# Delta-rule scan: ScalarE multiplies the state by its decay, VectorE adds the product in one instruction, ScalarE copies outputs once per two chunks

## The chip, the core and the metric

The kernel runs on one core of a Trainium2 chip. The metric is the device time of one execution in microseconds (us). Three runs of the kernel before took 1014.36, 1018.92 and 1019.56 us; the median is 1018.92 us. PE is TensorE (matrix products; PEld its weight loads), DVE is VectorE, ACT is ScalarE, POOL is GpSimd, SP is SyncE, which here only starts transfers. All data is float32.

## The reference

Two decoder layers. Layer 1 has 12 gated delta-rule heads of width 128 beside attention heads. For each head the 256 tokens are cut into four chunks of 64, and the state, a 128x128 matrix, is carried from chunk to chunk:

```python
def step(state, xs):
    u_c, w_c, q_c, k_c, a_c, gl = xs
    v_new = u_c - jnp.einsum('bhcd,bhde->bhce', w_c, state)
    o = jnp.einsum('bhcd,bhde->bhce', q_c, state) + jnp.einsum('bhcs,bhse->bhce', a_c, v_new)
    state = state * jnp.exp(gl)[..., None, None] + jnp.einsum('bhcd,bhce->bhde', k_c, v_new)
    return state, o
```

The output `o` is then normalized by its root mean square over the head's 128 columns, multiplied by a gain and by silu(z), concatenated with the attention's output, and projected. A convolutional feed-forward layer follows. Only the loop above and the normalization right behind it are touched by the change.

## The kernel before

The five engines run five instruction streams, written out by hand in the order in which they run; semaphores (`wait_ge`, `then_inc`) tie them together. Almost all of the program is matrix products of streamed weights: ACT rounds half a weight unit (`w_hi`), DVE takes the rest (`w_lo`), PE multiplies three ways, and SP loads units ahead.

The scan is on lines 1107 to 1172 (PE), 1646 to 1658 (ACT) and 2298 to 2357 (DVE). It goes through 12 steps, chunk by chunk and in each chunk three groups of four heads: `SCAN`, line 446, so step n is chunk c = n // 3 and group g = n % 3. The two 64-row halves of a tile belong to the even and the odd chunk of a pair (`row_half`).

PE in round n:
- `states(n)`: the state products, K·S into bank 0 and Q·S into one of three output banks (`SCAN_O[n % 3]`); only from chunk 1 on. It waits per head for `c_state` and, from step 6 on, for `c_o` (line 1115), the count of output copies, since the output bank is used again.
- `update(n - 2)`: the update product K^T·v_new into bank 6 or 7, after `c_vnew`.
- `solve_and_read(n - 1, n - 2)`: the solve of step n-1 (the inverse times `resid`) mixed, head by head, with the read of step n-2 (`attn_t` times `v_new`), which completes the output bank of step n-2. In a round where the two belong to different chunks, both write the same half of the rows.

DVE in round n: `values(n - 2)` makes `v_new` from the solve and beta; `residual(n)` makes `resid` from K·S; `states(n - 2)` makes the new state from the update product (a copy in chunk 0; later, for each head, state times decay plus product, line 2328). `mean_squares(0)` and `inverse_roots(0)`, for the first 128 tokens' normalization, stand in rounds 9 and 11.

ACT, for each step: wait until the read is done (`c_o_mm`), four squares with a row sum (`o_sq`), then a copy of the half bank into `o_tok`, which counts `c_o`. A square root for the first 128 tokens stands before step 9 (`root(0)`).

After the scan DVE scales `o_tok`, PE turns it (`OUT_STEPS`, line 1173), DVE multiplies by gain and silu(z), ACT rounds, DVE takes the rest, and the output projection `out1` begins among these steps. SP waits for the last output copy (line 556) before it loads `ada_out1`, whose place in memory is that of the scan's keys and values.

Of the kernel before, what the change touches and what calls it, by code (L numbers as in the profile page):

```python
# [16 lines left out]
ACT = mybir.ActivationFunctionType  # L17
ALU = mybir.AluOpType
# [3 lines left out]
P = 128  # L22
# [6 lines left out]
GH, GD, GC = 12, 128, 64  # L29
# [98 lines left out]
def build(nc, w_dram, ada_dram, x_dram, prm_dram, row_dram, cst_dram, bucket_dram, rel_dram, scratch, out_dram):  # L128
    with ExitStack() as ctx:
# [119 lines left out]
        k_junk = sb("k_junk", [P, 4, GD], at=at_hi)  # L249

        resid = sb("resid", [P, 2, 2, 4, GD], at=at_hi)
        v_new = sb("v_new", [P, 2, 3, 4, GD], at=at_lo)
        o_tok = sb("o_tok", [P, NB, GH, GD], at=extra)
        o_sq = sb("o_sq", [P, 3, 4, GD], at=at_hi + 8 * KB)
# [7 lines left out]
        def C(name, a=0, n=None, p0=0, p1=P):  # L262
# [16 lines left out]
        w_rounded, w_split, w_used = sem("w_rounded"), sem("w_split"), sem("w_used")  # L279
        ada_rows_mm, ada_copied = sem("ada_rows_mm"), sem("ada_copied")  # L280
        ada_terms, ada_added, mods_read = sem("ada_terms"), sem("ada_added"), sem("mods_read")
        act_step, dve_step = sem("act_step"), sem("dve_step")
        prm_turned, prm_ready, c_ready = (sem(n) for n in ("prm_turned", "prm_ready", "c_ready"))
        vec_mm, vec_copied = sem("vec_mm"), sem("vec_copied")
        gain_made, g_spread, g_copied = (sem(n) for n in ("gain_made", "g_spread", "g_copied"))
# [30 lines left out]
        c_ks_mm, c_resid, c_tr_mm, c_vnew, c_o_mm, c_o, c_u_mm, c_state = (  # L316
            sem(n) for n in ("scan_ks_mm", "scan_resid", "scan_tr_mm", "scan_vnew", "scan_o_mm", "scan_o", "scan_u_mm", "scan_state"))
# [133 lines left out]
        def _(sp):  # L451
# [101 lines left out]
            for m in (78, 79):  # L553
                load_ada(m)
            stream(n_q1 + 8, n_out1 + 6)
            sp.wait_ge(c_o, 12)
            for m in range(80, 86):
                load_ada(m)
            stream(n_out1 + 6, n_out1 + 9)
# [17 lines left out]
        def _(pe):  # L577
# [500 lines left out]
            def gdn():  # L1078
# [28 lines left out]
                def states(n):  # L1107

                    c, g = SCAN[n]
                    if not c:  # L1110
                        return
                    if n >= 4:
                        pe.wait_ge(c_resid, n)
                    if n >= 6:
                        pe.wait_ge(c_o, n - 5)
                    for q in range(4):
                        h = 4 * g + q
                        pe.wait_ge(c_state, 4 * (3 * (c - 1) + g) + (q + 1 if c > 1 else 4))
                        last = mm(BANKS[0][row_half(c), q * GD:q * GD + GD], conv1[:, 12 + h, c * GC:c * GC + GC], state[:, h])
                        mm(SCAN_O[n % 3][row_half(c + 1), q * GD:q * GD + GD], conv1[:, h, c * GC:c * GC + GC], state[:, h], q == 0, False)  # L1120
                    last.then_inc(c_ks_mm, 1)

                def update(n):

                    c, g = SCAN[n]
                    pe.wait_ge(c_vnew, n + 1)
                    if c == 3:
                        return
                    if n >= 2:
                        pe.wait_ge(c_state, 4 * n - 4)  # L1130
                    for q in range(4):
                        for e in range(2):
                            last = mm(BANKS[6 + n % 2][row_half(e), q * GD:q * GD + GD], k_tok[:, c // 2, 4 * g + q, e * GC:e * GC + GC], v_new[:, c % 2, g, q])
                    last.then_inc(c_u_mm, 1)
# [37 lines left out]
                        solve_and_read(n - 1, n - 2)  # L1172
                for n, (g, b) in enumerate(OUT_STEPS):
                    pe.wait_ge(o_scaled, n + 1)
                    pe.wait_ge(*((o_mixed, n - 2) if n >= 3 else (c_o, 10 + n)))
                    for q in range(4):
                        last = mm(PB[1 + n % 3][:, q * P:q * P + P], o_tok[:, b, 4 * g + q], C("ident", GC, P))
                    last.then_inc(o_turned, 1)
                    if n in OUT_BETWEEN:
                        accumulate(2, (OUT_BETWEEN.index(n),))  # L1180
# [89 lines left out]

        @block.scalar
        def _(act):
            chain = [0]

            def link(ins):

                chain[0] += 1
                ins.then_inc(act_step, 1)
                act.wait_ge(act_step, chain[0])

            def ada_copy(i):

                act.wait_ge(ada_rows_mm, i + 1)
# [329 lines left out]
            def gdn():  # L1613
                flat = lambda ap: ap.rearrange("p a b -> p (a b)")

                stream("z1", z_to_silu, some=(4,))
                act.wait_ge(zeroed, 5)
                act.wait_ge(b_solved, 1)
                for q in range(2):
                    r = slice(32 * q, 32 * q + 32)  # L1620
                    act.activation(block_rows[r, :, q], block_inv[r], ACT.Copy).then_inc(b_moved, 1)
                for q in range(2):
                    r = slice(32 * q, 32 * q + 32)
                    act.activation(block_cols[r, :, q], block_inv[r].rearrange("p j r c -> p j c r"), ACT.Copy).then_inc(b_moved, 1)
                stream("z1", z_to_silu, some=(5,))
                for u, bank in enumerate(BLOCK_BANKS[0:4]):
                    act.wait_ge(b_mm, u + 2)
                    act.activation(block_dst(inv, u), block_src(bank), ACT.Copy).then_inc(b_moved, 1)
                stream("z1", z_to_silu, some=(6,))
                for lv in range(LEVELS):  # L1630
                    for m in range(3):
                        s8 = slice(8 * m, 8 * m + 8)
                        act.wait_ge(i_y_mm, 3 * lv + m + 1)
                        act.activation(flat(step_y[:, s8]), BANKS[m][:, :], ACT.Copy).then_inc(i_y, 1)
                    for m in range(3):
                        if (lv, m) in Z_WITH:
                            stream("z1", z_to_silu, some=(Z_WITH[lv, m],))
                stream("z1", z_to_silu, some=(11,))

                def root(b):  # L1640

                    act.wait_ge(o_ms, b + 1)
                    act.activation(S("o_rms", 12 * b, 12), S("o_rms", 12 * b, 12), ACT.Sqrt).then_inc(o_root, 1)

                act.activation(M("root_table", 0, 1), EPS, ACT.Sqrt)
                for n, (c, g) in enumerate(SCAN):
                    b, r, bank = c // 2, row_half(c + 1), SCAN_O[n % 3]
                    if n == 9:
                        root(0)
                    act.wait_ge(c_o_mm, n + 1)  # L1650
                    if n >= 6:
                        act.wait_ge(o_sqd, 4 * n - 20)
                    for q in range(4):
                        act.activation(o_sq[r, g, q], bank[r, q * GD:q * GD + GD], ACT.Square,
                                       accum_out=S("o_rms", b * GH + 4 * g + q, 1, r.start, r.stop)).then_inc(o_sqd, 1)
                    act.activation(o_tok[r, b, 4 * g:4 * g + 4], bank[r, :].rearrange("p (a d) -> p a d", a=4),
                                   ACT.Copy).then_inc(c_o, 1)
                root(1)
                for n, (g, b) in enumerate(OUT_STEPS):
                    if n in (2, 3):  # L1660
# [87 lines left out]
        def _(dve):  # L1748
# [516 lines left out]
            def gdn():  # L2265
# [51 lines left out]
                def states(n):  # L2317
                    c, g = SCAN[n]
                    if c == 3:
                        return  # L2320
                    b, j = c // 2, c % 2
                    dve.wait_ge(c_u_mm, n + 1)
                    if c == 0:
                        dve.tensor_copy(state[:, 4 * g:4 * g + 4], BANKS[6 + n % 2][:, :].rearrange("p (a d) -> p a d", a=4)).then_inc(c_state, 4)
                        return
                    for q in range(4):
                        h = 4 * g + q
                        dve.scalar_tensor_tensor(state[:, h], state[:, h], S(f"tot{j}", b * GH + h, 1),  # L2328
                                                        BANKS[6 + n % 2][:, q * GD:q * GD + GD], ALU.mult, ALU.add).then_inc(c_state, 1)

                dve.wait_ge(g_tot, 2)
                dve.wait_ge(zeroed, 6)
# [3 lines left out]
                stream("z1", some=(11,))  # L2336
                def mean_squares(b):

                    dve.wait_ge(o_sqd, 24 * b + 24)
                    dve.scalar_tensor_tensor(S("o_rms", 12 * b, 12), S("o_rms", 12 * b, 12), 1.0 / GD, S("o_eps", 12 * b, 12),  # L2340
                                             ALU.mult, ALU.add).then_inc(o_ms, 1)

                def inverse_roots(b):

                    dve.wait_ge(o_root, b + 1)
                    link(dve.reciprocal(S("o_inv", 12 * b, 12), S("o_rms", 12 * b, 12)))
                    dve.wait_ge(c_o, 6 * b + 6)

                for n in range(2, len(SCAN) + 2):
                    values(n - 2)  # L2350
# [227 lines left out]
```

## Time and profile before

| what | value |
|---|---|
| median of three runs | 1018.92 us |
| the profiled execution | 1018.59 us |
| its span | 1016.8 us |
| mean granted TensorE clock | 0.99 |
| PE busy | 970.4 us, 95% |
| DVE busy | 776.5 us, 76% |
| ACT busy | 616.0 us, 61% |
| scan, first resid copy to last output copy | 718.27 to 757.85 us |

The span is the time from the first to the last recorded instruction; 1.8 us of the execution lie around it. The busy time of an engine is an average over stages. What bounds a stage is read from its own rows: a row of a timeline has the start, the duration, the engine, the line and the operation, and in square brackets how long the engine was idle before it and which operation released it. Instructions that directly follow one another are merged into one row (x4), whose duration goes from the first start to the last end; they overlap by a little. PE's matrix products of 128x128 float32 stand in the trace as two records each. The granted clock is 1.00 at 2.4 GHz and 0.5 at 1.2 GHz.

### The profile page before, as it was taken

To read this page: it belongs to the slowest core of one execution; us is meant where nothing else is said; L and a number is where in the kernel's file an instruction comes from. 1 tells how busy PE (TensorE), PEld (TensorE's weight loads), DVE (VectorE), ACT (ScalarE), POOL (GpSimd) and SP (SyncE) were. 2 spreads that over 40 slices of the span, in tenths; PEclk is the share of its full clock that TensorE was granted. 3 is DMA by queue.
4 is the path that set the end of the run, shared out by engine and by line. 5 is a ranking of instruction groups with operands and counts; after the bars stand their busy time and mean duration, and the time that the engine had idled before them with its cause. 6 is when DMAs were issued, how large, how long until landed. Compare 5 with 4: busy or idle time off the path is not lost.

```text
span 1016.8 us, 24681 instructions
## 1 busy us (share of the span) xinstructions
PE 970.4 (95%) x8661; PEld 896.3 (88%) x8661; DVE 776.5 (76%) x1650; ACT 616.0 (61%) x1396; POOL 18.3 (2%) x18
## 2 busy tenths in 40 slices
PE   4999999989999999999999989999999999999997
PEld 3999987767899999888999979889887899999786
DVE  1688546677778888988788889886779988888855
ACT  2666667675766666437666676754464576666444
POOL 0000000000000000000000000113000000000000
PEclk8999999989999999999999999999999999999999
DMA  9857683627665666784577645233217756666562
GB/s 341 304 175 231 230 331 126 244 105 267 225 214 183 186 185 180 287 320 124 156 244 223 204 152 170 74 97 93 64 51 263 277 159 183 186 184 178 175 193 97
DMA packets 55829, 195.29 MB, mean 192 GB/s; under 512 B 6179, under 2 KB 8355, under 8 KB 55628
## 3 DMA queue, kind: packets, MB, share of 16 engines
q1 hardware_dynamic: 55756, 194.30, 58.0%
q8 instruction: 48, 0.79, 0.3%
q14 instruction: 25, 0.20, 0.1%
HBM read 193.20 MB, written 1.07 MB: 191 GB/s over the span
## 4 chain that ended last, share of the span: by engine, by line
PE 82%; DVE 9%; ACT 3%; DMA 3%; issue 2%; SPq 1%; DVEq 0%; ACTq 0%
PE proj L579 56%; PE acc L579 24%; DVE w_lo L1765 2%; DMA raw<-in_w_stream 2%; DMA ada_long<-in_ada_stream 1%; ACT w_hi L1298 1%; DVE ada_sum L1780 1%; DVE yn L1936 0%; SPq L469 0%; DVE y_mix L2166 0%; DVE x L1943 0%; DVE conv L1841 0%; DVE state L2328 0%; DVE ada_pairs L1780 0%; DVE v_new L2314 0%
## 5 line engine op out<-in xcount | busy, mean ns | idle before, releaser
L1765 DVE TENSOR_TENSOR w_lo<-raw,w_hi 128x512 fp32r<-128x512 f32 x522 | 354.3, 685 | 74.5 <-ACT w_hi L1298 73.0
L1298 ACT ACTIVATE w_hi<-raw 128x512 fp32r<-128x512 f32 x522 | 323.0, 624 | 127.6 <-PE acc L579 103.2
L579 PE MATMUL proj<-h_hi,w_hi 128*128 128x256 f32 x1384 | 396.0, 286 | 3.9 <-DVE conv L1841 1.4
L579 PE MATMUL proj<-h_hi,w_lo 128*128 128x256 f32 x1384 | 392.9, 284 | 0.0
L579 PE MATMUL proj<-h_lo,w_hi 128*128 128x256 f32 x1384 | 392.9, 284 | 0.0
L579 PEld LDWEIGHTS proj<-h_hi,w_hi 128*128 128x128 f32 x1384 | 266.9, 193 | 7.6 <-issue 2.2
L579 PEld LDWEIGHTS proj<-h_lo,w_hi 128*128 128x128 f32 x1384 | 266.9, 193 | 0.0
L579 PEld LDWEIGHTS proj<-h_hi,w_lo 128*128 128x128 f32 x1384 | 266.9, 193 | 0.0
L579 PE MATMUL acc<-w_hi,a_hi 128*128 128x512 f32 x304 | 121.7, 400 | 2.4 <-DVE w_lo L1765 1.2
L579 PE MATMUL acc<-w_lo,a_hi 128*128 128x512 f32 x304 | 118.6, 390 | 0.0
L579 PE MATMUL acc<-w_hi,a_lo 128*128 128x512 f32 x304 | 118.5, 390 | 0.0
L1841 DVE SCALAR_TENSOR_TENSOR conv<-proj,prm,conv 128x255 f32 (+1 forms) x168 | 80.0, 477 | 28.1 <-ACT conv L1344 28.1
L579 PEld LDWEIGHTS acc<-w_hi,a_hi 128*128 128x128 f32 x304 | 57.1, 188 | 16.5 <-issue 4.0
L579 PEld LDWEIGHTS acc<-w_lo,a_hi 128*128 128x128 f32 x304 | 57.1, 188 | 12.4
L579 PEld LDWEIGHTS acc<-w_hi,a_lo 128*128 128x128 f32 x304 | 57.2, 188 | 10.9
L1841 DVE SCALAR_TENSOR_TENSOR yg<-proj,prm,yg 128x255 f32<-128x255 f32 x88 | 42.1, 479 | 24.3 <-ACT yg L1361 24.2
L1344 ACT ACTIVATE conv<-proj,prm 128x256 f32 (+1 forms) x56 | 28.3, 506 | 52.8 <-PE proj L579 52.8
L1841 DVE SCALAR_TENSOR_TENSOR yv<-proj,prm,yv 128x255 f32<-128x255 f32 x88 | 42.1, 478 | 18.1 <-ACT yv L1361 18.1
L1361 ACT ACTIVATE yg<-proj,prm 128x256 f32<-128x256 f32 x44 | 24.8, 564 | 43.2 <-PE proj L579 43.2
L1361 ACT ACTIVATE yv<-proj,prm 128x256 f32<-128x256 f32 x44 | 24.8, 564 | 38.3 <-PE proj L579 38.3
L1780 DVE SCALAR_TENSOR_TENSOR ada_sum<-ada_long,c_cols,ada_sum 128x512 f32<-128x512 f32 (+1 forms) x49 | 32.7, 668 | 0.2
L1349 ACT ACTIVATE conv<-conv (+1 forms) x56 | 22.8, 407 | 4.0 <-DVE conv L1841 4.0
(333 smaller groups left out, 1193.6 us busy)
## 6 DMA issues: line engine op xcount, KB each, us to landing
raw<-in_w_stream SPq DMA_DIRECT2D x264, 512.0 KB, 3.6
ada_long<-in_ada_stream SPq DMA_DIRECT2D x40, 512.0 KB, 7.1
ada_first<-in_ada_stream SPq DMA_DIRECT2D x24, 512.0 KB, 5.1
ada_out<-in_ada_stream SPq DMA_DIRECT2D x12, 512.0 KB, 4.8
ada_mid<-in_ada_stream SPq DMA_DIRECT2D x8, 512.0 KB, 6.5
ada_ssd<-in_ada_stream SPq DMA_DIRECT2D x8, 512.0 KB, 5.0
ada_ssd<-in_ada_stream SPq DMA_DIRECT2D x8, 256.0 KB, 12.0
bias<-bias_scratch SPq DMA_DIRECT2D x2, 1024.0 KB, 6.1
```

What stands on the lines that cost most here:

```text
L579: return pe.matmul(out, a, b, start=start, stop=stop, skip_group_check=True)
L1298: act.activation(hi, src, ACT.Copy).then_inc(w_rounded, 1)
L1344: act.activation(dst[:, ds(k, 1), :], one(ps), ACT.Identity, bias=b, scale=w).then_inc(conv_first, 1)
L1349: act.activation(dst[:, ds(k, 1), :], dst[:, ds(k, 1), :], ACT.Silu).then_inc(conv_done, 1)
L1361: act.activation((yv if half else yg)[:, s], ps, ACT.Identity, bias=b, scale=w).then_inc(up_first, 1)
L1765: dve.tensor_tensor(lo, src, hi.bitcast(F32), ALU.subtract).then_inc(w_split, 1)
L1780: dve.scalar_tensor_tensor(dst, w, c_, dst, ALU.mult, ALU.add).then_inc(ada_terms, 1)
L1841: dve.scalar_tensor_tensor(dst(slice(s, SEQ)), ps(slice(0, SEQ - s)), w(width - 1 - s), dst(slice(s, SEQ)), ALU.mult, ALU.add).then_inc(do ...
```

## The change

What it does, in six parts:

- A new tile `decayed` of [128, 12, 128] is placed at 66 KB of the arena, where `off` of the inverse was.
- ACT writes `decayed[h] = state[h] * tot[h]` for each head, in steps of chunks 0 and 1, when the state of this step is there (`c_state`), and counts a new semaphore `c_decayed`, once a step.
- DVE's state update of chunks 1 and 2 is one addition of `decayed` and the bank's 512 columns, after `c_u_mm` and `c_decayed`. `c_state` counts steps instead of heads, and PE's state products wait for the state of all four heads at once.
- ACT copies an output bank only in odd chunks, all 128 rows (two chunks) together, and then squares from `o_tok`. `c_o` counts up to 6 instead of 12, the squares up to 24 instead of 48.
- PE's wait for `c_o` stands in steps 6 to 8 only, with the same number n - 5; the waits of SP, of the turning products and of DVE on these counts are adapted.
- An unused helper of ACT (`link`) goes.

```diff
-            sp.wait_ge(c_o, 12)
+            sp.wait_ge(c_o, 6)
...
-                    if n >= 6:
+                    if 6 <= n < 9:
                         pe.wait_ge(c_o, n - 5)
+                    pe.wait_ge(c_state, n - 2)
                     for q in range(4):
                         h = 4 * g + q
-                        pe.wait_ge(c_state, 4 * (3 * (c - 1) + g) + (q + 1 if c > 1 else 4))
...
-                    pe.wait_ge(*((o_mixed, n - 2) if n >= 3 else (c_o, 10 + n)))
+                    pe.wait_ge(*((o_mixed, n - 2) if n >= 3 else (c_o, 4 + n)))
...
                 for n, (c, g) in enumerate(SCAN):
-                    b, r, bank = c // 2, row_half(c + 1), SCAN_O[n % 3]
+                    b, bank = c // 2, SCAN_O[n % 3]
+                    if c < 2:
+                        act.wait_ge(c_state, n + 1)
+                        for q in range(4):
+                            h = 4 * g + q
+                            last = act.activation(decayed[:, h], state[:, h], ACT.Copy,
+                                                  scale=S(f"tot{(c + 1) % 2}", (c + 1) // 2 * GH + h, 1))
+                        last.then_inc(c_decayed, 1)
+                    if c % 2 == 0:
+                        continue
                     if n == 9:
                         root(0)
                     act.wait_ge(c_o_mm, n + 1)
-                    if n >= 6:
-                        act.wait_ge(o_sqd, 4 * n - 20)
+                    act.activation(o_tok[:, b, 4 * g:4 * g + 4], bank[:, :].rearrange("p (a d) -> p a d", a=4),
+                                   ACT.Copy).then_inc(c_o, 1)
+                    act.wait_ge(c_o, 3 * b + g + 1)
+                    if b:
+                        act.wait_ge(o_sqd, 4 * g + 4)
                     for q in range(4):
-                        act.activation(o_sq[r, g, q], bank[r, q * GD:q * GD + GD], ACT.Square,
-                                       accum_out=S("o_rms", b * GH + 4 * g + q, 1, r.start, r.stop)).then_inc(o_sqd, 1)
-                    act.activation(o_tok[r, b, 4 * g:4 * g + 4], bank[r, :].rearrange("p (a d) -> p a d", a=4),
-                                   ACT.Copy).then_inc(c_o, 1)
+                        act.activation(o_sq[:, g, q], o_tok[:, b, 4 * g + q], ACT.Square,
+                                       accum_out=S("o_rms", b * GH + 4 * g + q, 1)).then_inc(o_sqd, 1)
...
                     if c == 0:
-                        dve.tensor_copy(state[:, 4 * g:4 * g + 4], BANKS[6 + n % 2][:, :].rearrange("p (a d) -> p a d", a=4)).then_inc(c_state, 4)
+                        dve.tensor_copy(state[:, heads], added).then_inc(c_state, 1)
                         return
-                    for q in range(4):
-                        h = 4 * g + q
-                        dve.scalar_tensor_tensor(state[:, h], state[:, h], S(f"tot{j}", b * GH + h, 1),
-                                                        BANKS[6 + n % 2][:, q * GD:q * GD + GD], ALU.mult, ALU.add).then_inc(c_state, 1)
+                    dve.wait_ge(c_decayed, n - 2)
+                    dve.tensor_tensor(state[:, heads], decayed[:, heads], added, ALU.add).then_inc(c_state, 1)
```

Three places in the order of the instructions. The first is ACT from the square root's table load to the outputs of steps 3 and 4. Before, the scan begins there with the outputs of steps 0 to 2 (`scan_o_mm` is the semaphore `c_o_mm`):

```order
L1645 ACT_TABLE_LOAD
L1645 ACTIVATE small<-cst 128x1
L1654 ACTIVATE o_sq,small<-proj 64x128 [waits scan_o_mm]
L1654 ACTIVATE o_sq,small<-proj 64x128 x3
L1656 ACTIVATE o_tok<-proj 64x512
L1654 ACTIVATE o_sq,small<-proj 64x128 [waits scan_o_mm]
L1654 ACTIVATE o_sq,small<-proj 64x128 x3
L1656 ACTIVATE o_tok<-proj 64x512
```

In the changed kernel three groups of decays stand there, and from step 3 on decays, copy and squares of a step follow one another (`scan_state` is `c_state`, `scan_o` is `c_o`). These are the rows from step 2 on:

```order
L1645 ACTIVATE decayed<-state,small 128x128 [waits scan_state]
L1645 ACTIVATE decayed<-state,small 128x128 x3
L1645 ACTIVATE decayed<-state,small 128x128 [waits scan_state]
L1645 ACTIVATE decayed<-state,small 128x128 x3
L1653 ACTIVATE o_tok<-proj 128x512 [waits scan_o_mm]
L1659 ACTIVATE o_sq,small<-o_tok 128x128 [waits scan_o]
L1659 ACTIVATE o_sq,small<-o_tok 128x128 x3
L1645 ACTIVATE decayed<-state,small 128x128 [waits scan_state]
L1645 ACTIVATE decayed<-state,small 128x128 x3
L1653 ACTIVATE o_tok<-proj 128x512 [waits scan_o_mm]
```

The copy has moved before the squares and behind the decays of its own step; the outputs of chunk 0 are gone from here and are part of the copies of steps 3 to 5.

The second place is DVE from step 3's state to step 4's. Before:

```order
L2307 TENSOR_TENSOR resid<-v_tok,proj 64x512 [waits scan_ks_mm]
L2328 SCALAR_TENSOR_TENSOR state<-state,small,acc 128x128 [waits scan_u_mm]
L2328 SCALAR_TENSOR_TENSOR state<-state,small,acc 128x128 x3
L2314 TENSOR_TENSOR v_new<-acc,small 64x512 [waits scan_tr_mm]
L2307 TENSOR_TENSOR resid<-v_tok,proj 64x512 [waits scan_ks_mm]
```

The changed kernel, at the same place:

```order
L2310 TENSOR_TENSOR resid<-v_tok,proj 64x512 [waits scan_ks_mm]
L2330 TENSOR_TENSOR state<-decayed,acc 128x512 [waits scan_decayed,scan_u_mm]
L2317 TENSOR_TENSOR v_new<-acc,small 64x512 [waits scan_tr_mm]
L2310 TENSOR_TENSOR resid<-v_tok,proj 64x512 [waits scan_ks_mm]
L2330 TENSOR_TENSOR state<-decayed,acc 128x512 [waits scan_decayed,scan_u_mm]
```

Four instructions have become one, with one more wait; the order of the rest is the same.

The third place is PE at the state products of step 6 and the update product behind them. Before:

```order
L579 MATMUL proj<-state,conv_73 64x128 [waits scan_state,scan_o,scan_resid]
L579 MATMUL proj<-state,conv_73 64x128
L579 MATMUL proj<-state,conv_73 64x128 [waits scan_state]
L579 MATMUL proj<-state,conv_73 64x128
L579 MATMUL proj<-state,conv_73 64x128 [waits scan_state]
L579 MATMUL proj<-state,conv_73 64x128
L579 MATMUL proj<-state,conv_73 64x128 [waits scan_state]
L579 MATMUL proj<-state,conv_73 64x128
L579 MATMUL acc<-v_new,k_tok 64x128 [waits scan_state,scan_vnew]
```

The changed kernel, at the same place:

```order
L580 MATMUL acc<-resid,inv_t 64x128
L580 MATMUL proj<-v_new,attn_t 64x128
L580 MATMUL proj<-state,conv_73 64x128 [waits scan_state,scan_o,scan_resid]
L580 MATMUL proj<-state,conv_73 64x128 x7
L580 MATMUL acc<-v_new,k_tok 64x128 [waits scan_state,scan_vnew]
```

The waits for single heads are gone; the wait for `c_o` stands where it stood, and the read above it (`proj<-v_new,attn_t`) is that of step 4, one round behind the read of step 3.

## Rows read from the trace of the kernel before

**Rows 1.** The page: its span, and the chain that ended last by engine.

```profile
span 1016.8 us, 24681 instructions
...
PE 82%; DVE 9%; ACT 3%; DMA 3%; issue 2%; SPq 1%; DVEq 0%; ACTq 0%
```

**Rows 2.** Stretches: length, busy PE, PEld, DVE, ACT, POOL; PEclk, DMA, GB/s.

```profile
732.00:751.00 19.00, 18.36 (x294) 17.40 (x291) 14.90 (x38) 9.88 (x56) 0.00 (x0) 1.00 0.01 3
...
773.00:815.00 42.00, 41.58 (x193) 32.98 (x194) 40.83 (x88) 20.04 (x40) 0.00 (x0) 1.00 0.78 272
```

**Rows 3.** Timeline of PE in the scan: start, duration, line, operation, idle before.

```profile
732.29 0.32 PE L579 MATMUL acc<-v_new,k_tok 128*64 128x128 f32 x1
...
734.09 1.13 PE L579 MATMUL proj<-state,conv 128*64 128x128 f32 x16
735.41 1.09 PE L579 MATMUL acc<-v_new,k_tok 128*64 128x128 f32 x16 [0.20 <-DVE v_new L2314]
...
737.21 1.04 PE L579 MATMUL proj<-state,conv 128*64 128x128 f32 x16
738.46 1.09 PE L579 MATMUL acc<-v_new,k_tok 128*64 128x128 f32 x16 [0.20 <-DVE v_new L2314]
...
740.92 0.32 PE L579 MATMUL proj<-state,conv 128*64 128x128 f32 x1
...
741.86 0.32 PE L579 MATMUL acc<-v_new,k_tok 128*64 128x128 f32 x1
...
743.66 1.13 PE L579 MATMUL proj<-state,conv 128*64 128x128 f32 x16
744.87 1.09 PE L579 MATMUL acc<-v_new,k_tok 128*64 128x128 f32 x16
```

**Rows 4.** Timeline of DVE: a subtraction in the inverse, and the scan.

```profile
715.80 0.69 DVE L2291 TENSOR_TENSOR inv_t<-inv_t,proj 128x512 f32<-128x512 f32 x1 [1.79 <-PE proj L579]
...
733.51 1.12 DVE L2328 SCALAR_TENSOR_TENSOR state<-state,small,acc 128x128 f32<-128x128 f32 x4 [0.18 <-PE acc L579]
734.67 0.69 DVE L2314 TENSOR_TENSOR v_new<-acc,small 64x512 f32<-64x512 f32 x1
...
736.56 1.12 DVE L2328 SCALAR_TENSOR_TENSOR state<-state,small,acc 128x128 f32<-128x128 f32 x4 [0.49 <-PE acc L579]
...
752.62 0.23 DVE L2346 RECIPROCAL small<-small 128x12 f32<-128x12 f32 x1 [0.31 <-ACT small L1643]
```

**Rows 5.** Timeline of ACT: the SSD stage, and outputs of steps 4 and 5.

```profile
199.45 1.13 ACT L1553 ACTIVATE lmat<-acc,small 128x128 f32<-128x128 f32 x4
200.44 0.62 ACT L1559 ACTIVATE cexp<-acc 128x512 f32<-128x512 f32 x1
...
737.46 0.27 ACT L1654 ACTIVATE o_sq<-proj 64x128 f32<-64x128 f32 x1 [1.31 <-PE proj L579]
...
741.33 0.27 ACT L1654 ACTIVATE o_sq<-proj 64x128 f32<-64x128 f32 x1 [2.27 <-PE proj L579]
```

**Rows 6.** Groups of ACT's instructions by form: count, busy us, mean ns, idle before.

```profile
L1467 ACT ACTIVATE scores<-scores,small 128x128 f32<-128x128 f32 x16 | 6.2, 389 | 0.0
L1286 ACT ACTIVATE ada_rows<-proj 128x128 f32<-128x128 f32 x11 | 2.9, 279 | 16.4 <-PE proj L579 16.4
L1460 ACT ACTIVATE att_v<-proj 128x512 f32<-128x512 f32 x2 | 1.1, 587 | 0.0
```

**Rows 7.** A pause of PE and the stretches after it; a stretch with another pause.

```profile
608.75 1.23 PE L1006 MATMUL acc<-cst,conv 128*128 128x128 f32 x8 [1.72 <-issue]
...
610.00:612.00 2.00, 2.00 (x12) 2.00 (x12) 2.00 (x5) 1.70 (x13) 0.00 (x0) 0.51 0.99 406
612.00:614.00 2.00, 2.00 (x13) 2.00 (x13) 1.96 (x5) 0.63 (x1) 0.00 (x0) 0.64 0.98 385
...
720.00:724.00 4.00, 2.46 (x30) 2.12 (x30) 3.36 (x7) 2.39 (x4) 0.00 (x0) 1.00 0.41 117
```

**Rows 8.** Waits of SP's queue: us in total, times, longest.

```profile
SPq L469 <- ACT o_tok L1656: 35.1, 1, 35.1
```

More of the change, by code:

```diff
@@ L251, in build @@
         resid = sb("resid", [P, 2, 2, 4, GD], at=at_hi)
+        decayed = sb("decayed", [P, GH, GD], at=arena + 66 * KB)
         v_new = sb("v_new", [P, 2, 3, 4, GD], at=at_lo)
@@ L281, in build @@
         ada_terms, ada_added, mods_read = sem("ada_terms"), sem("ada_added"), sem("mods_read")
-        act_step, dve_step = sem("act_step"), sem("dve_step")
+        dve_step = sem("dve_step")
         prm_turned, prm_ready, c_ready = (sem(n) for n in ("prm_turned", "prm_ready", "c_ready"))
@@ L315, in build @@
         g_scaled = sem("gdn_scaled")
-        c_ks_mm, c_resid, c_tr_mm, c_vnew, c_o_mm, c_o, c_u_mm, c_state = (
-            sem(n) for n in ("scan_ks_mm", "scan_resid", "scan_tr_mm", "scan_vnew", "scan_o_mm", "scan_o", "scan_u_mm", "scan_state"))
+        c_ks_mm, c_resid, c_tr_mm, c_vnew, c_o_mm, c_o, c_u_mm, c_state, c_decayed = (
+            sem(n) for n in ("scan_ks_mm", "scan_resid", "scan_tr_mm", "scan_vnew", "scan_o_mm", "scan_o", "scan_u_mm", "scan_state", "scan_decayed"))
         o_ms = sem("o_ms")
@@ L1129, in update @@
                     if n >= 2:
-                        pe.wait_ge(c_state, 4 * n - 4)
+                        pe.wait_ge(c_state, n - 1)
                     for q in range(4):
@@ L1272, in _ @@
         def _(act):
[L1273 to L1279, printed above, removed]
             def ada_copy(i):
@@ L2320, in states @@
                         return
-                    b, j = c // 2, c % 2
+                    heads, added = slice(4 * g, 4 * g + 4), BANKS[6 + n % 2][:, :].rearrange("p (a d) -> p a d", a=4)
                     dve.wait_ge(c_u_mm, n + 1)
                     if c == 0:
-                        dve.tensor_copy(state[:, 4 * g:4 * g + 4], BANKS[6 + n % 2][:, :].rearrange("p (a d) -> p a d", a=4)).then_inc(c_state, 4)
+                        dve.tensor_copy(state[:, heads], added).then_inc(c_state, 1)
                         return
-                    for q in range(4):
-                        h = 4 * g + q
-                        dve.scalar_tensor_tensor(state[:, h], state[:, h], S(f"tot{j}", b * GH + h, 1),
-                                                        BANKS[6 + n % 2][:, q * GD:q * GD + GD], ALU.mult, ALU.add).then_inc(c_state, 1)
+                    dve.wait_ge(c_decayed, n - 2)
+                    dve.tensor_tensor(state[:, heads], decayed[:, heads], added, ALU.add).then_inc(c_state, 1)
                 dve.wait_ge(g_tot, 2)
@@ L2337, in mean_squares @@
                 def mean_squares(b):
-                    dve.wait_ge(o_sqd, 24 * b + 24)
+                    dve.wait_ge(o_sqd, 12 * b + 12)
                     dve.scalar_tensor_tensor(S("o_rms", 12 * b, 12), S("o_rms", 12 * b, 12), 1.0 / GD, S("o_eps", 12 * b, 12),
@@ L2346, in inverse_roots @@
                     link(dve.reciprocal(S("o_inv", 12 * b, 12), S("o_rms", 12 * b, 12)))
-                    dve.wait_ge(c_o, 6 * b + 6)
+                    dve.wait_ge(c_o, 3 * b + 3)
                 for n in range(2, len(SCAN) + 2):
```

## The prediction

> **What bounds the kernel now.** I read the page's span and chain first: one execution of 1018.59 us, of which 1016.8 us are the span, and a chain that runs 82% through PE and 9% through DVE [rows 1]. So a change counts only by how much later or earlier PE gets through the scan. Then the stretches: in the middle of the scan PE is busy 18.36 of 19 us at full clock, and in the output projection behind it PE is busy 41.58 and DVE 40.83 of 42 us [rows 2]. PE has hardly any idle time for the change to give back. Last, the timelines of PE, DVE and ACT through the scan [rows 3 to 5].
>
> I number a step by n = 3c + g (chunk c, head group g). On PE a round is: state products of step n (K·S and Q·S), update product of n-2, then solve of n-1 mixed with the read of n-2. The state products of steps 6, 7, 8 start at 734.09, 737.21 and 740.92, the update products of steps 3, 4, 5 before them at 732.29, 735.41 and 738.46 [rows 3]. So the gap from an update product to the next state products is 1.80, 1.80 and 2.46 us. These three gaps decide the case. From state products to the next update product PE needs 0.94 us where nothing is late (740.92 to 741.86). It takes 1.32, 1.25 and 1.21 us at 734.09, 737.21 and 743.66, because v_new is late: DVE writes the state from 733.51 to 734.63, v_new only after it at 734.67, and PE starts at 735.41 [rows 3, 4]. That is the wait the change goes for: 0.38, 0.31 and 0.27 us, and once more about 0.27 in the next step of the same kind.
>
> **Part by part: the DVE add.** Four SCALAR_TENSOR_TENSOR of 128x128 (1.12 us together) become one add of 128x512 with one operand in PSUM, as the inverse's subtraction at 715.80: 0.69 us [rows 4]. v_new starts 0.43 us earlier. All four waits go: -(0.38 + 0.31 + 0.27 + 0.27) = -1.23 us. What is late next is PE's state products themselves: they used to start after the first head's state, and now wait for all four. The add starts 1.15 us after the update product (735.41 to 736.56), lasts 0.69, and a hand-over takes 0.05 (v_new ends 735.36, PE starts 735.41): 1.89 us instead of 1.80. In chunk 3's first two steps this costs 0.09 each, +0.18 us. In chunk 2 it disappears in the larger term below.
>
> **The decays on ACT.** 24 multiplications of 128x128 with a column as scale. The nearest row is the SSD stage's Relu of 128x128 with a column as bias: four take 1.13 us, and the next instruction starts 0.99 us after the first [rows 5]. I take 0.99. Low end: a 128x128 copy without a column takes 279 ns, 0.09 less than 0.37, so 0.62. High end: four at 389 ns (128x128 from SBUF with a column) without overlap, 1.56 [rows 6]. The decays of chunk 0 cost nothing: ACT has lost its output work there, and DVE needs them three steps later. Those of chunk 1 are on the path, because of what stands behind them.
>
> **The output copies.** In the kernel before, ACT copied a half bank after each step. Step 6's wait for c_o >= 1 was for step 0's copy, long done. Now c_o counts only the odd chunks' copies, and the wait was kept: step 6 needs the copy of step 3, step 7 of 4, step 8 of 5. Each of these banks gets its last product (the read of n-3) in the very round before. And on ACT the copy stands behind the four decays of the same step, which wait for DVE's add. So the path is: update product of n-3, add, four decays, copy, state products of n. The copy is 128x512: 0.59 us [rows 6].
>
> Step 6: the add runs 733.51 to 734.20; hand-over 0.05; decays 0.99; copy 0.59; hand-over 0.05: 735.88 instead of 734.09, +1.79 us. Step 7, from the update product: 1.15 + 0.69 + 0.05 + 0.99 + 0.59 + 0.05 = 3.52 us instead of 1.80, +1.72. Step 8: the same 3.52 instead of 2.46, +1.06; here the read reaches ACT 2.87 us after the update product (738.46 to 741.33 [rows 3, 5]), just when the decays are through (2.88), so cheaper decays would gain nothing. Sum: +4.57 us. Step 9 and later have no such wait. Cover for the first two, were the decays not ahead, is thin too: the read reaches ACT 2.05 us after its update product (735.41 to 737.46).
>
> The Trainium skill (TensorE: Matmul & The Clock Gate, "Architectural detail: the array is 16× 32×32, not 1× 128×128") says that ScalarE and VectorE work their queues strictly first in, first out. That speaks against this change: by it the copy can't pass the decays, and the sum below stands; were it otherwise the copies would wait for the reads alone (2.05 + 0.64 us twice and 2.87 + 0.64 once, +2.83 over the gaps of before), and the sum would be about +1.5 us. No row here shows ACT overtaking.
>
> **The end of the scan.** DVE's reciprocal at 752.62 had waited 0.31 us for ACT's square root, which stood behind nine output rounds [rows 4]. ACT now reaches the root early: -0.31 us. The squares moved from PSUM halves to o_tok of 128 partitions halve in number, and nothing waits for them but mean_squares, which comes later. In chunk 3 ACT copies before it squares, so the turning of o_tok doesn't wait more. SP's wait, now for c_o >= 6 and 35.1 us long before [rows 8], ends with step 11's copy, which now stands before that step's squares and not behind them: it moves later by less than PE does, so its loads have no less time.
>
> **Sum:** -1.23 + 0.18 + 4.57 - 0.31 = +3.2 us. Against the profiled execution 1018.59 that is 1021.8. The median of the three runs is 1018.92, 0.3 above it, so I forecast 1022.1 us. With the decays' two ends: at 0.62 steps 6 and 7 get 0.37 cheaper each, +2.5; at 1.56 all three get 0.57 dearer, +4.9. A copy with the scale column may be either, so both ends stay: 1021.4 to 1023.8. Nothing behind takes the delay back: the chain in the output projection begins with DVE work behind the scan's last step.
>
> **Rivals.** First, not slower: only the intended part happens. If the copies were done when PE asks, -1.23 - 0.31 and the whole-state waits of four steps (0.09 each, +0.36) remain: -1.2 us, 1017.7. For it: the PE waits on v_new are really there. Against: the copy would have to be done 1.80 us after an update product, and the add and hand-overs alone take 1.89. 8%.
>
> Second, slower: the clock. After the three new pauses of PE (1.8, 1.7 and 1.1 us) it may be granted the half clock. For it: PE stood idle 1.72 us before 608.75, and from 610 to 612 the granted clock was 0.51, to 614 0.64: that loses (0.49 + 0.36) x 2 = 1.7 us of full-speed work. Against: PE also stood still within 720 to 724 (2.46 us busy of 4), and the clock stayed at 1.00 [rows 7]. One fall gives +4.9, 1023.8; two give +6.6, 1025.5. It decides from the second fall on. The levels are 2.4 and 1.2 GHz. The Trainium skill (same page, "A second HAM failure mode: psum-queue depth-cycling") describes this: pauses between matmul groups at bank turns make the clock swing. The trace has the fall behind one such pause and none behind another. 17%.
>
> Third, the delay is absorbed: DVE, nearly full in the output projection, sets the pace there, and if its work could start before the scan's end, the time would be about 1019.5. Against: its first split of that stage stands in order behind the last output step. 5%. The forecast itself gets 65%, anything else 5%.
>
> **How the numbers follow.** I call 0.5%, 5.1 us, what a measurement of this kernel can tell from no change. The forecast (+2.5 to +4.9) lies within it, but close enough to the edge that scatter carries some of it over: 11 of its 65 points go to slower, 2 to faster. Of the clock's 17, 9 are slower (two falls or one and scatter). The first rival gives 2 to faster, the rest 3 to slower and 1 to faster. Faster 0.05, same 0.72, slower 0.23. The three runs lie from 1014.36 to 1019.56, so a median can be off by a few us: the range is 1018 to 1026, which holds the forecast, one or two falls of the clock, and most of the absorbed case.
>
> **What would show it.** Right: in the profile after, PE idle before the state products of steps 6, 7, 8, released by ACT's copy of o_tok, 1.8, 1.7 and 1.1 us later than the gaps above; the add at 0.69 us with v_new right behind it; no PE wait on v_new; the reciprocal without a wait; the turning of o_tok about 3 us later. Wrong: state products that start 1.9 us after the update product in chunk 2, decays that take well under 0.6 or over 1.6 us, or a granted clock under 1 between 734 and 750.

## The result and the profile after

The changed kernel took 1022.30 us (median of 8 runs, 1021.41 to 1023.18); the kernel before, in 8 runs beside it, 1016.76. The ratio is 1.0044 with an interval of 1.0030 to 1.0057. The ratios in this text are not quotients of the two medians, which here lie 5.5 us (0.54%) apart. In a later set the changed kernel took 1022.55 us (8 runs) and the kernel before 1019.31 (25 runs): ratio 1.0034, 1.0017 to 1.0051, a difference of 3.2 us. The forecast was 1022.1 us, 3.2 over the median of three runs, 1018.92. The change makes the kernel slower, by about the 0.5% named in the prediction: both ratios are under it, the first pair of medians is just over.

The page after, as [rows 1]: the chain has two more points on PE and one less on DVE.

```profile
span 1021.1 us, 24633 instructions
...
PE 84%; DVE 8%; ACT 3%; issue 2%; DMA 1%; SPq 1%; DVEq 0%; ACTq 0%
```

Stretches after, with the columns of [rows 2]: the middle of the scan, and the output projection 42 us long.

```profile
731.00:750.00 19.00, 14.61 (x237) 13.57 (x233) 10.05 (x16) 9.30 (x40) 0.00 (x0) 1.00 0.01 2
775.80:817.80 42.00, 41.59 (x194) 32.98 (x195) 40.84 (x88) 20.04 (x40) 0.00 (x0) 1.00 0.78 271
```

In the scan PE was busy 18.36 of 19 us; now it is busy 14.61. The projection behind it is what it was (41.58 and 40.83 before). So the time went into the scan. PE's timeline there, as [rows 3]: update products of steps 3 to 6, state products of steps 6 to 9, and the first product that turns `o_tok`.

```profile
731.41 0.32 PE L580 MATMUL acc<-v_new,k_tok 128*64 128x128 f32 x1
...
735.21 1.09 PE L580 MATMUL proj<-state,conv 128*64 128x128 f32 x16 [1.74 <-ACT o_tok L1653]
736.10 1.07 PE L580 MATMUL acc<-v_new,k_tok 128*64 128x128 f32 x16
...
739.79 1.09 PE L580 MATMUL proj<-state,conv 128*64 128x128 f32 x16 [1.74 <-ACT o_tok L1653]
740.69 1.07 PE L580 MATMUL acc<-v_new,k_tok 128*64 128x128 f32 x16
...
744.38 1.09 PE L580 MATMUL proj<-state,conv 128*64 128x128 f32 x16 [0.91 <-issue]
745.27 1.07 PE L580 MATMUL acc<-v_new,k_tok 128*64 128x128 f32 x16
...
747.22 1.09 PE L580 MATMUL proj<-state,conv 128*64 128x128 f32 x16
...
758.30 1.94 PE L580 MATMUL proj<-cst,o_tok 128*128 128x128 f32 x15
```

The three gaps are 3.80, 3.69 and 3.69 us instead of 1.80, 1.80 and 2.46. The read right above step 6's state products is that of step 3 (the text on the third place of the change calls it that of step 4), so the bank that step 6 waits for has only just been completed. The copy of `o_tok` on ACT (line 1653) ends two of the pauses by name. For the third the profile names nobody ("issue"), but ACT's rows, those of [rows 5] in the changed kernel, end 0.10 us before it as before the second:

```profile
733.35 1.27 ACT L1645 ACTIVATE decayed<-state,small 128x128 f32<-128x128 f32 x4 [2.16 <-DVE state L2330]
734.53 0.57 ACT L1653 ACTIVATE o_tok<-proj 128x512 f32<-128x512 f32 x1
...
737.93 1.28 ACT L1645 ACTIVATE decayed<-state,small 128x128 f32<-128x128 f32 x4 [1.51 <-DVE state L2330]
739.12 0.57 ACT L1653 ACTIVATE o_tok<-proj 128x512 f32<-128x512 f32 x1
...
742.52 1.28 ACT L1645 ACTIVATE decayed<-state,small 128x128 f32<-128x128 f32 x4 [1.52 <-DVE state L2330]
743.70 0.58 ACT L1653 ACTIVATE o_tok<-proj 128x512 f32<-128x512 f32 x1
```

Each copy follows its decays at once, and the decays wait for DVE's add. DVE, as [rows 4]: step 3's add, `v_new`, the next `resid`, step 6's add, the reciprocal.

```profile
732.63 0.69 DVE L2330 TENSOR_TENSOR state<-decayed,acc 128x512 f32<-128x512 f32 x1 [0.18 <-PE acc L580]
733.50 0.69 DVE L2317 TENSOR_TENSOR v_new<-acc,small 64x512 f32<-64x512 f32 x1 [0.19 <-PE acc L580]
736.30 0.68 DVE L2310 TENSOR_TENSOR resid<-v_tok,proj 64x512 f32<-64x512 f32 x1 [2.11 <-PE proj L580]
...
746.38 0.69 DVE L2330 TENSOR_TENSOR state<-decayed,acc 128x512 f32<-128x512 f32 x1 [0.23 <-PE acc L580]
...
755.38 0.23 DVE L2347 RECIPROCAL small<-small 128x12 f32<-128x12 f32 x1
```

The add takes 0.69 us instead of 1.12, and DVE then idles 2.11 us for PE. I measure the scan from the first product of step 3's update to the first turning product: 731.41 to 758.30, 26.89 us, against 732.29 to 755.52, 23.23 us. The end of the latter in the kernel before:

```profile
755.52 2.11 PE L579 MATMUL proj<-cst,o_tok 128*128 128x128 f32 x16
```

That is +3.66 us. The profiled executions differ by 4.31 us, 1022.90 against 1018.59; the rest lies outside the scan, where the granted clock falls in other places from run to run (below).

### The profile page after: what moved, and what is told of

Read it like the earlier page. It is cut to its first block, busy times and chain, and to the rows that moved or that the text cites. A ratio compares the mean times of both kernels' runs of the same rounds, so it can differ in the third digit from the quotient of the medians.

```text
span 1021.1 us, 24633 instructions
## 1 busy us (share of the span) xinstructions
PE 972.7 (95%) x8661; PEld 898.4 (88%) x8661; DVE 774.0 (76%) x1632; ACT 615.2 (60%) x1366; POOL 18.3 (2%) x18
## 4 chain that ended last, share of the span: by engine, by line
PE 84%; DVE 8%; ACT 3%; issue 2%; DMA 1%; SPq 1%; DVEq 0%; ACTq 0%
PE proj L580 58%; PE acc L580 25%; DVE w_lo L1768 2%; DMA ada_long<-in_ada_stream 1%; ACT w_hi L1291 1%; DVE ada_sum L1783 1%; PE acc L850 1%; DVE yn L1939 0%; DVE y_mix L2169 0%; DVE x L1946 0%; DVE conv L1844 0%; DVE ada_pairs L1783 0%; SPq L470 0%; DVE scores L2011 0%; DVE a_lo L2178 0%
```

## The experiments

Three theories. **Place**: PE waits for a copy that stands behind the decays in ACT's queue. **Load**: the decays cost as work, whoever stands behind them. **Clock**: the new pauses make the granted clock fall, and that is a part of the loss. The measure is the scan as defined above; "gaps" are update product to state products for steps 6, 7 and 8. The medians of adds alone, pairs alone, copy first and before, again stand beside 35 runs of the kernel before on one chip (1018.36 us), those of the other four beside 25 on another (1019.31 us). Each median is of 12 runs, of 8 for changed, again and of 6 for decays twice.

| kernel | gaps, us | scan, us | median, us | ratio to before |
|---|---|---|---|---|
| before | 1.80, 1.80, 2.46 | 23.23 | 1018.36; 1019.31 | |
| changed, again | 3.79, 3.69, 3.69 | 26.89 | 1022.55 | 1.0034 (1.0017 to 1.0051) |
| adds alone | 2.04, 1.94, 2.41 | 22.55 | 1017.75 | 0.9988 (0.9975 to 1.0000) |
| pairs alone | 2.83, 2.72, 3.52 | 25.02 | 1019.91 | 1.0019 (1.0005 to 1.0034) |
| copy first | 2.83, 2.73, 3.52 | 24.78 | 1019.71 | 1.0011 (0.9998 to 1.0024) |
| before, again | 1.80, 1.80, 2.46 | 23.23 | 1018.96 | 1.0005 (0.9992 to 1.0018) |
| decays twice | 4.97, 4.86, 5.74 | 32.12 | 1028.03 | 1.0086 (1.0066 to 1.0107) |
| adds, root early | 2.05, 1.94, 2.41 | 22.28 | 1016.04 | 0.9976 (0.9964 to 0.9988) |
| pauses filled | 3.74, 3.62, 3.62 | 26.77 | 1022.70 | 1.0042 (1.0028 to 1.0056) |

**Adds alone.** The changed kernel with the outputs as before: ACT copies a half bank after each step, and all counts are the old ones.

```diff
-                    if 6 <= n < 9:
+                    if n >= 6:
                         pe.wait_ge(c_o, n - 5)
...
-                    if c % 2 == 0:
-                        continue
...
+                    for q in range(4):
+                        act.activation(o_sq[r, g, q], bank[r, q * GD:q * GD + GD], ACT.Square,
+                                       accum_out=S("o_rms", b * GH + 4 * g + q, 1, r.start, r.stop)).then_inc(o_sqd, 1)
+                    act.activation(o_tok[r, b, 4 * g:4 * g + 4], bank[r, :].rearrange("p (a d) -> p a d", a=4),
                                    ACT.Copy).then_inc(c_o, 1)
```

> The changed kernel with ACT's outputs as before: half a bank each step, squares, then copy, all counts as before; the decays on ACT and the one add on DVE stay. I measure the scan from step 3's first update product to the first turning product: 23.23 us before, 26.89 changed. Place theory (only the wait of PE for a bank copy that stands behind its own step's decays costs anything): no step waits for a fresh copy, so the pauses go and the shorter add stays: 23.23 - 1.23 + 0.18 = 22.2 us, about 1 us faster than before in the median. Load theory (24 decays are simply too much work for ACT): ACT has 1.18 us of decays and 1.7 us of outputs a step, more than in the changed kernel, so the scan is no shorter than 25 us.

The first product of step 3's update and the first turning product:

```profile
732.49 0.32 PE L580 MATMUL acc<-v_new,k_tok 128*64 128x128 f32 x1
...
755.04 2.11 PE L580 MATMUL proj<-cst,o_tok 128*128 128x128 f32 x16
```

The scan took 22.55 us. All 24 decays are there, and the scan is 0.68 us shorter than before: Load falls. `v_new` is no longer late (0.89 to 0.94 us from state products to update product), but the wait for the whole state costs 0.14 to 0.27 us in each of four gaps, where I had 0.09 in two. That is why the scan is 0.35 us longer than expected. In the median the gain is 0.6 us, and the interval of the ratio reaches 1.0000, so the time alone doesn't show it.

**Pairs alone.** The kernel before with the copies and squares of the change and its counts, but four fused state instructions on DVE and no decays.

```diff
-                    if n >= 6:
+                    if 6 <= n < 9:
                         pe.wait_ge(c_o, n - 5)
...
+                    if c % 2 == 0:
+                        continue
...
-                    act.activation(o_tok[r, b, 4 * g:4 * g + 4], bank[r, :].rearrange("p (a d) -> p a d", a=4),
+                    act.activation(o_tok[:, b, 4 * g:4 * g + 4], bank[:, :].rearrange("p (a d) -> p a d", a=4),
                                    ACT.Copy).then_inc(c_o, 1)
```

> The changed kernel's outputs (one copy of a whole bank per two chunks) with the state as before (four multiply-adds on DVE, no decays on ACT). Place theory: the copy waits for the read alone. Steps 6 and 7 start 2.05 + 0.57 + 0.05 = 2.67 us after their update product instead of 1.80 (+0.87 each), step 8 3.49 instead of 2.46 (+1.03); v_new's two waits in chunk 2 vanish in the pauses (-0.69), the reciprocal's goes (-0.31): scan 25.0 us, median +1.8 us over before. Load theory: no decays, ACT has less to do than before, so the scan stays within 0.5 us of 23.2.

25.02 us: the pair copies alone cost the scan 1.79 us, and the time 1.6 (1019.91 to 1018.36). PE and ACT around step 7:

```profile
737.85 1.09 PE L580 MATMUL proj<-state,conv 128*64 128x128 f32 x16 [0.78 <-issue]
738.75 1.07 PE L580 MATMUL acc<-v_new,k_tok 128*64 128x128 f32 x16
```

```profile
737.16 0.60 ACT L1646 ACTIVATE o_tok<-proj 128x512 f32<-128x512 f32 x1 [1.71 <-PE proj L580]
```

ACT had idled 1.71 us for the last product of the read; the copy ends at 737.76 and PE starts at 737.85. So ACT, although it was idle, was too late here: the bank had only just been completed.

**Copy first.** The changed kernel with ACT's copy of a step ahead of its decays in steps 3 to 5. Chunk 0's decays, which have no copy beside them, stand in a branch of their own.

```diff
+                    if c % 2 == 0:
+                        if c < 2:
+                            act.wait_ge(c_state, n + 1)
...
+                            last.then_inc(c_decayed, 1)
+                        continue
+                    if n == 9:
+                        root(0)
+                    act.wait_ge(c_o_mm, n + 1)
+                    act.activation(o_tok[:, b, 4 * g:4 * g + 4], bank[:, :].rearrange("p (a d) -> p a d", a=4),
+                                   ACT.Copy).then_inc(c_o, 1)
                     if c < 2:
                         act.wait_ge(c_state, n + 1)
...
                         last.then_inc(c_decayed, 1)
-                    if c % 2 == 0:
-                        continue
-                    if n == 9:
-                        root(0)
-                    act.wait_ge(c_o_mm, n + 1)
-                    act.activation(o_tok[:, b, 4 * g:4 * g + 4], bank[:, :].rearrange("p (a d) -> p a d", a=4),
-                                   ACT.Copy).then_inc(c_o, 1)
```

> The changed kernel with one thing moved on ACT: in chunk 1 the copy of a step stands ahead of its four decays. Place theory: same pauses as with no decays, and the short add: 23.23 + 0.87 + 0.87 + 1.03 + 0.18 - 1.23 - 0.31 = 24.6 us, some 2.2 us less than the changed kernel. Load theory: ACT's work is the same, so the scan stays at 26.9 us.

The ends of the scan:

```profile
729.94 0.32 PE L580 MATMUL acc<-v_new,k_tok 128*64 128x128 f32 x1
...
754.72 2.05 PE L580 MATMUL proj<-cst,o_tok 128*128 128x128 f32 x16
```

24.78 us, 2.11 less than the changed kernel with the same instructions in another order: Place. The median is 1019.71. ACT at steps 4 and 5:

```profile
735.69 0.60 ACT L1653 ACTIVATE o_tok<-proj 128x512 f32<-128x512 f32 x1 [0.69 <-PE proj L580]
736.18 1.27 ACT L1659 ACTIVATE decayed<-state,small 128x128 f32<-128x128 f32 x4
...
740.10 0.60 ACT L1653 ACTIVATE o_tok<-proj 128x512 f32<-128x512 f32 x1 [1.48 <-PE proj L580]
740.60 1.27 ACT L1659 ACTIVATE decayed<-state,small 128x128 f32<-128x128 f32 x4
```

Step 8's gap falls only from 3.69 to 3.52: there the read ends nearly as late as the decays, as the prediction said.

**Before, again.** The kernel before under another name, to see what the comparison gives for no change.

> The kernel before, unaltered, for its scatter and granted clock. Its scan should be 23.2 us. The medians of before and changed differ by 5.5 us, the scans of the two profiles by 3.7. Clock theory: the rest is falls of TensorE's clock, so runs of this kernel show a mean granted clock above the changed kernel's 0.984 to 0.990, and among them the slower runs the lower clock. Place theory alone: the same clock, and a scatter that hides the rest.

Ratio 1.0005, with 1 in its interval. Its scan is 23.23 us again. The granted clock gives the clock theory no support: 0.983 to 0.991 over these 12 runs, 0.984 to 0.990 over the changed kernel's first 8. Within a set the slower runs tend to be those with the lower clock: of the 25 runs, the slowest (1021.91 us) had 0.983, the fastest (1016.20) 0.991. In the four sets in which it ran, the kernel before had medians of 1016.76 (8 runs, the three of the table among them), 1018.36 (35), 1018.96 (these 12) and 1019.31 (25). The first comparison's difference of 5.5 us holds some 2 us that the second, with 25 runs of before, doesn't have; the changed kernel's medians, 1022.30 and 1022.55, agree, so it is the kernel before whose 8 runs lay low. Whether that is scatter or the chip isn't shown.

**Decays twice.** The changed kernel, with each group of four decays done once more, ahead of it, into a tile that nobody reads.

```diff
+                        if n >= 2:
+                            act.wait_ge(c_decayed, n - 1)
+                        for q in range(4):
+                            act.activation(again[:, n % 2, q], state[:, 4 * g + q], ACT.Copy,
+                                           scale=S(f"tot{(c + 1) % 2}", (c + 1) // 2 * GH + 4 * g + q, 1))
```

> The changed kernel, but in every step of chunks 0 and 1 ScalarE does its four decays twice, first into a tile that nobody reads. Place theory (the three state products of steps 6, 7 and 8 wait for a copy that stands behind the decays): four more decays delay the copy by 1.18 us each time; the update products to state products of steps 6, 7, 8 take 3.80, 3.69 and 3.69 us in the changed kernel, so they take about 4.95, 4.85 and 4.85; the scan from step 3's update product to the first turning product goes from 26.89 to about 30.4 us, and the time rises by about 3.5 us over the changed kernel. Load theory (it is the amount of work on ScalarE and its memory traffic that costs, anywhere in the scan): the delay is spread over all nine gaps, chunk 0's and chunk 3's too. Rival of another cover (the read of the output bank ends last): step 8's gap stays under 4 us.

The first two gaps grow by 1.17 us each, one group of decays, and chunk 3's gaps don't grow (1.94, 1.96, 2.41): Place and its size hold. The third grows by 2.05, and the scan is 32.12 us, 1.7 over the 30.4 that I expected. The median is 5.5 us over that of changed, again, where I expected 3.5. PE shows why:

```profile
737.69 1.09 PE L581 MATMUL proj<-state,conv 128*64 128x128 f32 x16 [2.91 <-ACT o_tok L1659]
738.58 1.07 PE L581 MATMUL acc<-v_new,k_tok 128*64 128x128 f32 x16
...
743.44 1.98 PE L581 MATMUL proj<-state,conv 128*64 128x128 f32 x16 [2.91 <-ACT o_tok L1659]
745.17 1.95 PE L581 MATMUL acc<-v_new,k_tok 128*64 128x128 f32 x16
```

```profile
738.00:743.00 5.00, 2.53 (x47) 2.29 (x42) 2.06 (x3) 3.49 (x16) 0.00 (x0) 0.96 0.00 0
743.00:748.00 5.00, 4.56 (x38) 4.59 (x39) 1.36 (x2) 1.74 (x10) 0.00 (x0) 0.50 0.01 3
```

Behind the second pause of 2.91 us the granted clock (the column after POOL's) is 0.50, and the same products take 1.98 instead of 1.09 us. From that state product to the next one it costs 0.83 (1.73 instead of 0.90 to the update product) and 0.88 us (5.74 instead of the 4.86 of the gap ahead of it). The rest, 5.23 - 1.71 = 3.52 us over the changed kernel, is three groups of decays. So the mechanism of the clock rival exists in this scan; with pauses of 1.74 us it didn't set in, in either profile of the changed kernel.

**Pauses filled.** The changed kernel with 7, 7 and 4 products that nobody needs in bank 0 before the waits of steps 6, 7 and 8.

```diff
                     if 6 <= n < 9:
+                        for _ in range(4 if n == 8 else 7):
+                            mm(BANKS[0][row_half(c), 0:GD], C("ident", 0, GC), cst[:, 0:GD])
                         pe.wait_ge(c_o, n - 5)
```

> The changed kernel with products that nobody needs (7, 7 and 4 of them) in the first output bank's neighbour, bank 0, before the waits for the output copies of steps 6, 7 and 8. Place theory: the new pauses of TensorE (1.74, 1.74 and 0.91 us) shrink to nearly nothing, the state products start no earlier, the scan stays 26.9 us (27.5 at most) and the time the same as that of the changed kernel. Clock theory (the new pauses make the granted clock fall behind the scan and cost 1.4 to 1.7 us in each fall): without pauses the falls go and the median is 1.5 to 3 us under the changed kernel's.

PE's stretch over the whole scan here, and its idle time before step 6's state products:

```profile
726.00:760.00 34.00, 33.52 (x461) 31.68 (x458) 20.86 (x33) 16.56 (x70) 0.00 (x0) 1.00 0.01 2
```

```profile
732.93 1.69 PE L580 MATMUL proj<-cst 128*64 128x128 f32 x14
734.88 1.09 PE L580 MATMUL proj<-state,conv 128*64 128x128 f32 x16 [0.26 <-ACT o_tok L1655]
```

The pauses are gone (0.26 instead of 1.74 us), the scan is 26.77 us and the median 1022.70, that of the changed kernel, where the clock theory had 1.5 to 3 us less. So the loss doesn't come from the clock behind these pauses. It also shows that PE's busy share says nothing here: 33.52 of 34 us, and no faster.

**Changed, again.** The changed kernel once more, on the chip of decays twice and pauses filled.

> The changed kernel once more, on the same chip as the other runs of this set. Place theory: the scan's delay is 3.7 us, so the time is 3 to 4.5 us over the kernel before, ratio 1.003 to 1.0045. Clock theory: one fall of the clock belongs to the change's pauses, so 5 to 6 us, ratio 1.005 to 1.006, and the granted clock in the profile falls below 1 between the scan and the output projection again.

26.89 us and +3.2: as Place had it. In the stretches of this run, the pause ahead of the scan, the scan, and a later pause, the clock is full:

```profile
718.00:726.00 8.00, 6.46 (x84) 5.96 (x84) 6.56 (x12) 4.31 (x9) 1.38 (x2) 1.00 0.40 129
726.00:760.00 34.00, 29.56 (x433) 27.79 (x430) 20.73 (x33) 15.80 (x67) 0.00 (x0) 1.00 0.01 2
960.00:972.00 12.00, 10.57 (x50) 8.52 (x50) 9.26 (x19) 4.30 (x8) 0.00 (x0) 1.00 0.57 181
```

In the first profile of the same kernel the first stretch has 0.79 and the last 0.86:

```profile
718.00:726.00 8.00, 6.46 (x75) 6.12 (x75) 5.02 (x9) 3.67 (x8) 0.00 (x0) 0.79 0.41 133
726.00:760.00 34.00, 29.59 (x429) 27.81 (x426) 20.76 (x33) 16.18 (x68) 0.00 (x0) 1.00 0.01 1
960.00:972.00 12.00, 10.57 (x44) 8.34 (x42) 8.13 (x17) 3.36 (x7) 0.00 (x0) 0.86 0.55 171
```

The first of these falls lies ahead of the steps that the change delays, the second some 200 us behind the scan; between the scan and the projection, where the expectation placed one, neither profile has a fall. The mean granted clock over the runs of this set is 0.9879 for the changed kernel (8 runs) and 0.9873 for the kernel before (25).

**Adds, root early: a version faster than both.** Adds alone, and on ACT the square root one step earlier, so that the reciprocal doesn't wait for it.

```diff
-                    if n == 9:
+                    if n == 8:
                         root(0)
```

> The decays on ScalarE and the single add of the change, with the output copies of the kernel before (a half bank after each step), and the square root for the first 128 tokens one step earlier on ScalarE. Place theory: the scan from step 3's update product to the first turning product takes 22.55 us with the decays and adds alone; of this the reciprocal's wait for the root goes, at most 0.3 us, so 22.2 to 22.5, and the time is 0 to 2 us under the kernel before, about 5 us under the changed one. Load theory: the scan stays as long as in the changed kernel, 26.9 us.

22.28 us, 0.27 under adds alone, and 1016.04 us: ratio 0.9976, interval 0.9964 to 0.9988. The reciprocal follows the `resid` ahead of it:

```profile
749.64 0.69 DVE L2307 TENSOR_TENSOR resid<-v_tok,proj 64x512 f32<-64x512 f32 x1 [0.40 <-PE proj L580]
750.36 0.23 DVE L2344 RECIPROCAL small<-small 128x12 f32<-128x12 f32 x1
```

The scan explains 0.95 us of the gain; the interval reaches from 1.2 to 3.7 us. Where more than that would come from isn't shown.

## Why the prediction was right, and what was mis-sized

The time, the sign and the place came out as predicted. That the time agrees to 0.2 us is in part luck: the sum is 0.46 us short of the scan's 3.66, two of its terms erring in opposite directions, and the base, the median of three runs, lay 2.2 us over that of the eight runs beside the changed kernel. The terms, each read from the two profiles over the same steps:

| term | predicted, us | measured, us |
|---|---|---|
| waits on v_new go | -1.23 | -1.45 |
| bank waits of steps 6, 7, 8 | +4.57 | +5.12 |
| whole-state wait in chunk 3 | +0.18 | +0.25 |
| reciprocal's wait goes | -0.31 | -0.26 |
| sum | +3.2 | +3.66 |

- *Waits on v_new.* From state products to update product PE needs 0.89 to 0.90 us when nothing is late, where the best row of before had 0.94; the rest of the 1.45 is as worked out.
- *Bank waits.* The path was right, piece by piece. Step 7: update product to add 1.11 us (predicted 1.15), add 0.69, hand-over 0.03, decays 1.19 (0.99), copy 0.57 (0.59), hand-over 0.10 (0.05): 3.69 against 3.52. The mis-sized term is the decays. I took the row of four Relu from PSUM with a bias column (0.99), although the group that reads SBUF as the decays do, Exp with a bias column, had 389 ns each [rows 6]; the decays measure 386, and four hold the copy 1.18 us.
- The Trainium skill (ScalarE: Activation LUTs, "What ACT_TABLE_LOAD costs") gives 186 ns plus 0.833 ns per column, about 93 more for a pointer operand, and about 93 of overlap. An estimate by it is 386 ns for one decay and 1.17 us for four. The trace agrees (386 ns, 1.18 us), and it was the better price.
- *First in, first out.* The Trainium skill (TensorE: Matmul & The Clock Gate, "Architectural detail: the array is 16× 32×32, not 1× 128×128") has ScalarE in strict order. The trace agrees: in the changed kernel each copy starts only behind the start of its fourth decay, whose end it overlaps by about 0.1 us; step 4's copy starts at 739.12 although the read that it copies had ended at 738.01. Copy first, with the order turned round, gains 2.11 us. There the gaps of steps 6 to 8 grow by 3.02 us over before; the prediction had 2.83 for copies that wait for the reads alone.
- *Whole-state wait.* The hand-over from DVE's add to PE takes 0.15 us (add 746.38 to 747.07, state products 747.22), not the 0.05 of `v_new`. So chunk 3's gaps change by 0.15, 0.17 and -0.07, 0.25 us and not 0.18. I took the size from `v_new`, although the kernel before has rows of the pair itself, behind chunk 0's copies of the state, which are one instruction too:

```profile
727.21 0.69 DVE L2324 COPY state<-acc 128x512 f32<-128x512 f32 x1 [0.27 <-PE acc L579]
728.05 1.09 PE L579 MATMUL proj<-state,conv 128*64 128x128 f32 x16
```

The copy ends at 727.90, 0.15 us ahead of the state products; behind step 0's copy it is 0.06 us.

- *SP's wait* for the last output copy is 39.4 us after, 35.1 before [rows 8], and cost nothing, as the projection's stretch shows.
- *Clock rival.* Wrong for this change (clock 1.00 through the scan in both its profiles, and filling the pauses gains nothing), right as a mechanism (decays twice). I gave it 17%; which pause brings a fall and which doesn't couldn't be read from the rows of before.
- *Not slower* (8%) needed the copies to be early; *absorbed* (5%) needed slack behind the scan. Changed again loses 3.24 us with a scan 3.66 longer: what the stages behind give back, if anything, is under what the medians can tell.

## What to carry to other kernels

When output copies are merged over two accumulations of a bank, look up which instruction next writes that bank and count from its last writer: a wait that was for work long done can turn into one for work just finished, although its line didn't change. Put the instruction that another engine waits for ahead of those that only later steps need; here the same instructions in another order were worth 2.1 us. An edit with parts should be timed by part: the adds alone gained 0.7 us in the scan and the pair copies lost 1.8, and together they lost 3.7, since each stood in the other's way on ACT.

## What I had not expected of the hardware

Behind the second of two pauses of TensorE of 2.91 us (decays twice) the granted clock was 0.50, the lower of its levels; in the 5 us behind the first it was 0.96. In the changed kernel, behind three pauses of 1.74, 1.74 and 0.91 us, it stayed at 1.00. The pause of 1.54 us ahead of the scan lies in a stretch with 0.79 in one profile of the changed kernel and with 1.00 in the next.
